# Stick-breaking attention scores turned to queries on partitions, with sums over later keys by a scan

### What is the reference?

```python
z = jnp.einsum('bhqd,bhkd->bhqk', qb, kf)
log_beta = jax.nn.log_sigmoid(z)
log_not = jnp.where(mask, log_beta - z, 0.0)
later = lax.cumsum(log_not, axis=3, reverse=True) - log_not
a = jnp.where(mask, jnp.exp(log_beta + later), 0.0)
return jnp.einsum('bhqk,bhkd->bhqd', a, vf)
```

### What does the change do?

The scores come out with queries on partitions (the operands of the two products change places, and the mask is turned). The buffer holds, for each of two heads, 128 keys for the first query block and 256 keys for the second. VectorE makes the softplus of the scores, sums it backward along the keys in one scan over both heads, with a bf16 multiplier that is 0 at each row's last key and 1 elsewhere, and subtracts the sums from the scores. TensorE turns the logits in six 128x128 transposes into the same PSUM banks, and ScalarE takes the exponential from there. Cut to its core:

```diff
-        neg_ones = sb("neg_ones", [P, P])
-        neg_later = sb("neg_later", [P, P])
+        keep_sum = sb("keep_sum", [P, 2 * (SEQ + P)], BF16)
...
+            row_ends = keep_sum[:].rearrange("p (h c) -> p h c", h=2)
+            nc.gpsimd.memset(row_ends[:, :, P - 1:P], 0.0).then_inc(consts_made, 1)
+            nc.gpsimd.memset(row_ends[:, :, ZW - 1:ZW], 0.0).then_inc(consts_made, 1)
...
             def a_part(p):
                 def f():
-                    act.wait_ge(logit_ready, p + 1)
-                    w1 = wk[p % 2][0]
-                    nc.scalar.activation(qT[:, 2 * p:2 * p + 2, :], w1[:, :, 0:SEQ], ACT.Exp)
-                    nc.scalar.activation(kT[:, 2 * p:2 * p + 2, 0:P], w1[:, :, SEQ:ZW], ACT.Exp).then_inc(a_exp, 1)
+                    act.wait_ge(a_turned, p + 1)
+                    nc.scalar.activation(qT[:, 2 * p:2 * p + 2, :], ps[:, 4:6, 0:SEQ], ACT.Exp)
+                    nc.scalar.activation(kT[:, 2 * p:2 * p + 2, 0:P], ps[:, 4:6, SEQ:ZW], ACT.Exp).then_inc(a_exp, 1)
...
-                H[Z_AT[p] + 7].append(a_part(p))
+                H[Z_AT[p] + 8].append(a_part(p))
...
-                    nc.vector.scalar_tensor_tensor(w2, z, 0.0, w1, ALU.max, ALU.add)
-                    nc.vector.scalar_tensor_tensor(w1, z, 0.0, w1, ALU.min, ALU.subtract).then_inc(sp_ready, 1)
+                        dve.wait_ge(a_turned, p - 1)
+                    nc.vector.scalar_tensor_tensor(w2, z, 0.0, w1, ALU.max, ALU.add).then_inc(sp_ready, 1)
+                    dve.wait_ge(sp_ready, p + 1)
+                    sums, terms = (w.rearrange("p h c -> p (h c)")[:, ::-1] for w in (w1, w2))
+                    link(nc.vector.tensor_tensor_scan(sums, keep_sum[:, ::-1], terms, 0.0, ALU.mult, ALU.add))
...
             def a_part(p):
                 def f():
-                    w1 = wk[p % 2][0]
-                    dve.wait_ge(sp_ready, p + 1)
-                    dve.wait_ge(later_done, p + 1)
-                    nc.vector.tensor_tensor(w1, w1, ps[:, 4:6, 0:ZW], ALU.add).then_inc(logit_ready, 1)
+                    w1, w2 = wk[p % 2]
+                    nc.vector.tensor_tensor(w2, ps[:, 4:6, 0:ZW], w1, ALU.subtract).then_inc(logit_ready, 1)
...
                 H[Z_AT[p] + 4].append(z_part(p))
-                H[Z_AT[p] + 6].append(a_part(p))
+                H[Z_AT[p] + 5].append(a_part(p))
...
                     if p:
-                        pe.wait_ge(logit_ready, p)
+                        pe.wait_ge(a_exp, p)
                     for i in range(2):
                         h, bank = 2 * p + i, ps[:, 4 + i, :]
-                        mm(bank[:, 0:SEQ], kT[:, h, 0:P], qT[:, h, :], start=True, stop=False)
+                        mm(bank[:, 0:P], qT[:, h, 0:P], kT[:, h, 0:P], start=True, stop=False)
                         mm(bank[:, 0:P], ident_bf[:], mask_bf[:], start=False, stop=True)
-                        mm(bank[:, SEQ:ZW], kT[:, h, P:SEQ], qT[:, h, P:SEQ], start=True, stop=False)
+                        mm(bank[:, P:ZW], qT[:, h, P:SEQ], kT[:, h, :], start=True, stop=False)
                         last = mm(bank[:, SEQ:ZW], ident_bf[:], mask_bf[:], start=False, stop=True)
...
-            def later_part(p):
-                def f():
-                    w2 = wk[p % 2][1]
-                    pe.wait_ge(sp_ready, p + 1)
+            def turn_logits(p):
+                def f():
+                    pe.wait_ge(logit_ready, p + 1)
                     for i in range(2):
-                        o = ps[:, 4 + i, :]
-                        mm(o[:, 0:SEQ], neg_later[:], w2[:, i, 0:SEQ], start=True, stop=False)
-                        mm(o[:, P:SEQ], neg_ones[:], w2[:, i, SEQ:ZW], start=False, stop=True)
-                        last = mm(o[:, SEQ:ZW], neg_later[:], w2[:, i, SEQ:ZW], start=True, stop=True)
-                    last.then_inc(later_done, 1)
+                        for blk in range(3):
+                            cols = slice(blk * P, (blk + 1) * P)
+                            last = nc.tensor.transpose(ps[:, 4 + i, cols], wk[p % 2][1][:, i, cols], ident[:])
+                    last.then_inc(a_turned, 1)
...
-                H[Z_AT[p] + 3].append(later_part(p))
+                H[Z_AT[p] + 4].append(turn_logits(p))
```

More of the change, by code:

```diff
@@ L183, in build_kernel @@
         o_done, o_copied, r_taken, o_ready = sem("o_done"), sem("o_copied"), sem("r_taken"), sem("o_ready")
-        z_done, z_ln, sp_ready, later_done, logit_ready, a_exp, head_done, head_kept, head_hi, head_lo = (
-            sem(n) for n in ("z_done", "z_ln", "sp_ready", "later_done", "logit_ready", "a_exp",
+        z_done, z_ln, sp_ready, logit_ready, a_turned, a_exp, head_done, head_kept, head_hi, head_lo = (
+            sem(n) for n in ("z_done", "z_ln", "sp_ready", "logit_ready", "a_turned", "a_exp",
                              "head_done", "head_kept", "head_hi", "head_lo"))
@@ L267, in _ @@
             pool.dma_start(wgu_f, wgu).then_inc(setup_loaded, 16)
-            nc.gpsimd.memset(neg_ones[:], -1.0).then_inc(consts_made, 1)
-            nc.gpsimd.memset(neg_later[:], -1.0).then_inc(consts_made, 1)
+            nc.gpsimd.memset(keep_sum[:], 1.0).then_inc(consts_made, 1)
             nc.gpsimd.memset(incl[:], 1.0).then_inc(consts_made, 1)
@@ L273, in _ @@
             nc.gpsimd.memset(reset_f, 1.0).then_inc(consts_made, 1)
-            pool.wait_ge(consts_made, 6)
+            pool.wait_ge(consts_made, 5)
             nc.gpsimd.memset(reset_f.rearrange("p (c t) -> p c t", t=CHUNK)[:, :, 0:1], 0.0).then_inc(consts_made, 1)
-            nc.gpsimd.affine_select(out=neg_later[:], in_=neg_later[:], compare_op=ALU.is_ge, fill=0.0, base=-1,
-                                    pattern=[[-1, P]], channel_multiplier=1).then_inc(consts_made, 1)
+            row_ends = keep_sum[:].rearrange("p (h c) -> p h c", h=2)
+            nc.gpsimd.memset(row_ends[:, :, P - 1:P], 0.0).then_inc(consts_made, 1)
+            nc.gpsimd.memset(row_ends[:, :, ZW - 1:ZW], 0.0).then_inc(consts_made, 1)
             nc.gpsimd.affine_select(out=incl[:], in_=incl[:], compare_op=ALU.is_ge, fill=0.0, base=0,
@@ L280, in _ @@
             nc.gpsimd.affine_select(out=mask_bf[:], in_=mask_bf[:], compare_op=ALU.is_ge, fill=0.0, base=0,
-                                    pattern=[[-1, P]], channel_multiplier=1).then_inc(consts_made, 1)
+                                    pattern=[[1, P]], channel_multiplier=-1).then_inc(consts_made, 1)
             pool.wait_ge(consts_made, 10)
@@ L628, in f @@
                     if p >= 2:
-                        act.wait_ge(a_exp, p - 1)
+                        act.wait_ge(logit_ready, p - 1)
                     ln_of_exp(wk[p % 2][0], ps[:, 4:6, 0:ZW], z_ln)
@@ L1021, in f @@
                     if p >= 2:
-                        dve.wait_ge(sp_ready, p)
-                    nc.vector.scalar_tensor_tensor(w2, z, 0.0, w1, ALU.max, ALU.add)
-                    nc.vector.scalar_tensor_tensor(w1, z, 0.0, w1, ALU.min, ALU.subtract).then_inc(sp_ready, 1)
+                        dve.wait_ge(a_turned, p - 1)
[3 more added lines that the diff above has]
+                    link(nc.vector.tensor_tensor_scan(sums, keep_sum[:, ::-1], terms, 0.0, ALU.mult, ALU.add))
                 return f
@@ L1391, in _ @@
             pe.wait_ge(rows_copied, STRIPE0["av"] + 3)
-            pe.wait_ge(logit_ready, SB_H // 2)
+            pe.wait_ge(a_exp, SB_H // 2)
             wide(O, 0, True, heads)
```

### What did one profiled run look like?

How to read it: one execution, slowest core, us unless ns; L and a number is a source line. 1 busy time by engine, 2 the same in 40 slices (tenths; PEclk the granted TensorE clock), 3 DMA queues, 4 the chain that set the end, 5 groups by cost and what they waited for, 6 DMA issues and landing times.

```text
span 2343.5 us, 31228 instructions
## 1 busy us (share of the span) xinstructions
PE 2271.4 (97%) x10336; PEld 1870.8 (80%) x10336; DVE 1746.3 (75%) x1679; ACT 1142.7 (49%) x1379; POOL 14.3 (1%) x34
## 2 busy tenths in 40 slices
PE   5799999999999999999999999999999999999997
PEld 3578878788888888888878888887888888888886
DVE  7889788897777778898896865669765445556656
ACT  3353466354454455444455545545444455544442
POOL 1000000000000000000000000000000000000000
PEclk8899999999999999999999999999999999999998
DMA  9989888788888888979988865676776555655563
GB/s 390 390 307 367 322 329 304 307 301 337 331 322 329 323 332 334 343 255 346 342 300 298 317 232 179 245 274 237 274 280 220 188 186 181 207 194 191 197 225 126
DMA packets 145689, 653.91 MB, mean 279 GB/s; under 512 B 16400, under 2 KB 16656, under 8 KB 115520
## 3 DMA queue, kind: packets, MB, share of 16 engines
q1 hardware_dynamic: 144000, 642.05, 74.8%
q0 software_dynamic: 1600, 10.69, 1.2%
HBM read 650.57 MB, written 2.10 MB: 279 GB/s over the span
## 4 chain that ended last, share of the span: by engine, by line
PE 91%; DVE 5%; DMA 3%; issue 1%; SPq 0%; ACT 0%; DVEq 0%; ACTq 0%
PE ps L1073 28%; PE ps L1074 28%; PE ps L1077 28%; DMA R<-in_mods 2%; PE ps L1111 2%; DVE w_lo L680 1%; DMA mod_w<-in_mods 1%; PE ps L1124 1%; DVE mod_w L685 1%; DVE X L745 1%; DVE stats L747 0%; DVE S L744 0%; PE ps L1218 0%; PE ps L1234 0%; DVE R L685 0%
## 5 line engine op out<-in xcount | busy, mean ns | idle before, releaser
L680 DVE TENSOR_TENSOR w_lo<-raw,w_hi 128x1024 fp32r<-128x1024 f32 x768 | 935.0, 1223 | 539.5 <-ACT w_hi L321 510.6
L1073 PE MATMUL ps<-w_hi,h_hi 128*128 128x512 f32 x3072 | 1217.4, 396 | 0.0
L1074 PE MATMUL ps<-w_hi,h_lo 128*128 128x512 f32 x3072 | 1204.1, 392 | 0.0
L321 ACT ACTIVATE w_hi<-raw 128x1024 fp32r<-128x1024 f32 x768 | 810.2, 1059 | 751.6 <-PE ps L1077 678.2
L1077 PE MATMUL ps<-w_lo,h_hi 128*128 128x512 f32 x3072 | 828.7, 390 | 1.8 <-DVE w_lo L680 1.8
L1073 PEld LDWEIGHTS ps<-w_hi,h_hi 128*128 128x128 f32 x3072 | 581.7, 189 | 125.4 <-issue 5.5
L1077 PEld LDWEIGHTS ps<-w_lo,h_hi 128*128 128x128 f32 x3072 | 578.2, 188 | 123.8 <-DVE w_lo L680 2.6
L1074 PEld LDWEIGHTS ps<-w_hi,h_lo 128*128 128x128 f32 x3072 | 582.3, 190 | 117.8 <-issue 0.7
L685 DVE SCALAR_TENSOR_TENSOR mod_w<-mod_w,cs 128x2048 f32<-128x2048 f32 x200 | 456.9, 2285 | 14.7 <-ACT cs L437 7.8
L978 DVE TENSOR_TENSOR h_lo<-R,h_hi 128x512 fp32r<-128x512 f32 x128 | 87.7, 685 | 10.8 <-ACT h_hi L589 10.8
L358 ACT ACTIVATE S<-ps,b1t 128x256 f32<-128x256 f32 x128 | 50.2, 475 | 85.1 <-PE ps L1111 85.1
(11 more groups left out here) (150 smaller groups left out, 667.3 us busy)
## 6 DMA issues: line engine op xcount, KB each, us to landing
raw<-in_tiles SPq DMA_DIRECT2D x768, 512.0 KB, 4.3
mod_w<-in_mods SPq DMA_DIRECT2D x200, 1024.0 KB, 6.6
R<-in_mods SPq DMA_DIRECT2D x16, 1024.0 KB, 11.1
R<-in_ln_rows POOLq DMA_DIRECT2D x8, 1024.0 KB, 7.4
G<-in_mods SPq DMA_DIRECT2D x4, 1024.0 KB, 11.2
S<-in_mods SPq DMA_DIRECT2D x4, 1024.0 KB, 13.3
X<-in_x_rows SPq DMA_DIRECT2D x1, 2048.0 KB, 11.0
S<-in_b_rows POOLq DMA_DIRECT2D x2, 1024.0 KB, 7.3
```

Source lines behind the costliest of these rows:

```text
L321: nc.scalar.activation(w_hi[:, slot, :], raw[:, slot, :], ACT.Copy).then_inc(hi_ready, 1)
L680: nc.vector.tensor_tensor(w_lo[:, slot, :], raw[:, slot, :], w_hi[:, slot, :].bitcast(F32), ALU.subtract)\
L1073: mm(dst, h_hi[:, kt, toks], w_hi[:, slot, c], start=start, stop=False, skip_group_check=more)
L1074: return mm(dst, h_lo[:, kt, toks], w_hi[:, slot, c], start=False, stop=False, skip_group_check=more)
```

### How fast was the old version?

| what | value |
|---|---|
| median of 3 runs | 2348.51 us (2348.31 to 2348.55) |
| profiled execution, time | 2345.26 us |
| profiled execution, span | 2343.5 us |
| TensorE busy | 2271.4 us (97%) |
| VectorE busy | 1746.3 us (75%) |
| ScalarE busy | 1142.7 us (49%) |
| share of TensorE in the chain that ended last | 91% |
| VectorE, one tile split (L680) | mean 1223 ns, 768 of them |
| ScalarE, one tile split (L321) | mean 1059 ns, 768 of them |

### What was predicted before the run?

The prediction took TensorE to bound the eight score stages, with ScalarE and VectorE waiting for it. From 2348.5 us, less 8.8 (products replaced) and 1.1 (old wait), plus 5.2 (new waits), it forecast 2343.8 us, range 2340.5 to 2346.8.

### Faster or slower?

The edit hardly moved the run time (-0.32%).

The change makes the kernel faster: 2339.08 us median (2336.45 to 2342.45, 7 runs) against 2346.45 us (2344.69 to 2348.55, 7 runs) for the kernel before. The ratio is 0.9968, with a 95% interval of 0.9959 to 0.9977. The medians lie 7.4 us apart, and the interval makes the saving 5.4 to 9.6 us. The time lies 1.4 us under the lower end of the forecast range, and the saving is larger than the 4.7 us that the sum gave.

The account below looks back on a forecast made before the run.

Parts of the forecast that it names:

- the sum: Whole kernel time: 2348.5 - 8.8 - 1.1 + 5.2 = 2343.8 us.
- The main cause: Eight score stages, TensorE: six fp32 transposes (0.77 us) replace products with ones (1.87 us), giving back 8.8 us.
- The old wait: TensorE's wait for the removed second VectorE operation disappears, giving back 1.1 us more.
- The step that failed: First, second, fourth, last pair: modulation row makes TensorE wait about 1.2 us, with restart 1.3, together 5.2 us.
- a restart: TensorE in four of the eight pairs: raises the wait from about 1.2 us to 1.3 us.
- VectorE's longer work: VectorE's scan takes about 1.66 us, against 0.95 for the operation replaced; 1.07 us to spare in the pair shown.
- The rival that a backward scan with a bf16 multiplier costs twice as much: VectorE's scan: 1.66 us more in each pair, time 2352.8 us; chance of slower 0.05.
- The idea that VectorE counts only through what is left before TensorE's turn: Stretch of eight pairs: scanning twice adds 9.3 us; leaving the scan out shortens it from 165.50 to 163.9 us.
- the starting point: Time of the kernel before, from which the forecast's terms were reckoned: 2348.5 us.

### Why the prediction missed

Two measures are used here. The stretch of the eight score pairs is the time from the last matmul of tile 431 to that of tile 480: 173.61 us before, 165.49 after, 8.1 less. A step is the time from the last matmul of one tile to that of the next: 2.72 us when no other work is hooked in between.

**The main cause, and it was seen rightly.** TensorE sets the pace where the change acts, and the change takes column time from it. The six fp32 products with matrices of -1 cost 1.81 us a pair, the six transposes in their place 0.70, by the steps of the weight stream (4.53 us against 2.72, and 3.42 against 2.72). The prediction read 1.87 and 0.77, each a little too long, which cancels: forecast for eight pairs were 8.8 us; measured were 8.9. Putting transposes in place of the products in the kernel before, with VectorE and ScalarE untouched and the sums left out, shortened the stretch of the eight pairs by 8.99 us, from 173.61 to 164.62, more than the 8.1 of the whole change, and gave the same ratio for the whole time, 0.9968 (0.9959 to 0.9978).

**The old wait.** The prediction also counted the wait of TensorE, once in the kernel before, for the second VectorE operation that the change removes. That it would go was right too: 1.1 us forecast, 0.88 measured, as the products' step in the second pair was 5.41 us and in the others 4.53.

**The step that failed: the new waits were put at 5.2 us, and cost 1.64.** The prediction reckoned that in four pairs (first, second, fourth, last), where VectorE has a modulation row of 2.28 us before its subtraction, TensorE would stand waiting 1.3 us each. TensorE's arrival was taken from the one pair that was looked at, the third, with bare tiles before the turn, and carried over to all four. In three of them TensorE has other work hooked in before the turn, as the timeline of the kernel after shows. VectorE's side was right in the first, second and fourth pair, where the logits come about 1.3 us after the bare tiles would have ended, and too short in the last. The first pair:

```profile
1352.16 2.28 DVE L683 SCALAR_TENSOR_TENSOR mod_w<-mod_w,cs 128x2048 f32<-128x2048 f32 x1
...
1354.03 1.03 PEld L1109 LDWEIGHTS ps<-ident,S 128*128 128x128 f32 x8
...
1354.37 0.95 DVE L1030 TENSOR_TENSOR R<-ps,R 128x768 f32<-128x768 f32 x1
...
1355.37 0.64 PEld L1361 LDWEIGHTS ps<-ident,R 128*128 128x128 f32 x6 [0.32 <-DVE R L1030]
```

Eight row transposes (L1109) stand between the tile and the turn, and TensorE then idles 0.32 us. The second pair, with nothing in between:

```profile
1368.22 2.28 DVE L683 SCALAR_TENSOR_TENSOR mod_w<-mod_w,cs 128x2048 f32<-128x2048 f32 x1
...
1371.42 1.76 DVE L1024 TENSOR_TENSOR_SCAN R<-keep_sum,R 128x768 f32<-128x768 bf16 x1
...
1374.36 0.95 DVE L1030 TENSOR_TENSOR R<-ps,R 128x768 f32<-128x768 f32 x1
...
1375.36 0.64 PEld L1361 LDWEIGHTS ps<-ident,R 128*128 128x128 f32 x6 [1.38 <-DVE R L1030]
```

Here the wait is what was forecast: 1.38 us idle, 1.18 by the step. The 0.1 us a pair that the forecast added for a restart no run shows: the step grew by less than TensorE idled. The fourth pair has eight row transposes two tiles before the turn, which hold TensorE back by 0.9 us and VectorE not, as the timeline shows no idle time of it from its softplus at 1407.82 to the end of the subtraction at 1414.91:

```profile
1407.82 0.95 DVE L1021 SCALAR_TENSOR_TENSOR R<-ps,R 128x768 f32<-128x768 f32 x1
...
1408.23 1.03 PEld L1109 LDWEIGHTS ps<-ident,S 128*128 128x128 f32 x8
...
1411.75 2.28 DVE L683 SCALAR_TENSOR_TENSOR mod_w<-mod_w,cs 128x2048 f32<-128x2048 f32 x1
...
1413.96 0.95 DVE L1030 TENSOR_TENSOR R<-ps,R 128x768 f32<-128x768 f32 x1
...
1414.96 0.64 PEld L1361 LDWEIGHTS ps<-ident,R 128*128 128x128 f32 x6 [0.43 <-DVE R L1030]
```

And in the last pair the value products of two heads (L1375, L1376) stand ahead of the turn, and those of two others a tile before, 1.36 us of TensorE's time each by the steps (4.08 - 2.72). VectorE too has more to do there: it takes the low part of two heads' output twice before the subtraction (L1036, 0.69 us each), which the prediction's sum left out, so that without the value products TensorE would have waited about 2.5 us. With them the logits, ready at 1497.78, are there before TensorE asks for them at 1498.13:

```profile
1489.50 0.69 DVE L1036 TENSOR_TENSOR h_lo<-R,h_hi 128x512 fp32r<-128x512 f32 x1
...
1492.63 0.41 PEld L1375 LDWEIGHTS ps<-R 128*128 128x128 f32 x2
...
1496.23 0.69 DVE L1036 TENSOR_TENSOR h_lo<-R,h_hi 128x512 fp32r<-128x512 f32 x1
...
1496.71 0.41 PEld L1375 LDWEIGHTS ps<-R 128*128 128x128 f32 x2
...
1496.83 0.95 DVE L1030 TENSOR_TENSOR R<-ps,R 128x768 f32<-128x768 f32 x1
...
1498.13 0.69 PEld L1361 LDWEIGHTS ps<-ident,R 128*128 128x128 f32 x6
```

The costs by the steps are 0.26, 1.18, 0.20 and 0 us, together 1.64; with the scan left out none of these waits was left, and the stretch was 1.72 us shorter. That TensorE's other work is what hides the waits was tried in the first and the last pair: with the turn moved ahead of the work at its own tile the stretch grew from 165.49 to 167.33 us, and TensorE idled 1.39 us in the first pair and 1.17 in the last. For the fourth pair it is read from the timeline alone. The hooks were all in the source and in the trace of the kernel before, as the row transposes of the first and the fourth pair there show; the schedule was read for VectorE and not for TensorE:

```profile
1354.71 1.03 PEld L1111 LDWEIGHTS ps<-ident,S 128*128 128x128 f32 x8
...
1409.87 1.03 PEld L1111 LDWEIGHTS ps<-ident,S 128*128 128x128 f32 x8
```

**VectorE's longer work.** The scan was put at 1.66 us from a forward scan of 2048 elements in 4.417 us; it took 1.757, so this size was nearly right. The rival that a backward scan with a bf16 multiplier costs twice as much did not come true. The idea that VectorE counts only through what is left before TensorE's turn was right and held in both directions: with the scan left out the stretch shortened by 1.72 us, and with the scan done twice it grew by 8.95, in seven of eight pairs, though each edit moved 14.1 us of VectorE's work. The Trainium skill says in "DVE: opcode table, instruction layouts, handler registers and perf-mode slots", section 6, that the built-in scan runs at half throughput. The trace agrees roughly: the scan took 1.757 us and the subtraction of the same 128x768 0.949 us, a ratio of 1.85.

**The sum.** The stretch: -8.9 - 0.88 + 1.64 = -8.1 us, where the prediction had -8.8 - 1.1 + 5.2 = -4.7. So the stretch became 3.4 us shorter than forecast: 3.6 us of waits did not come, and the other two terms were off by 0.1 and 0.2. Between the medians of the whole time, 2346.45 and 2339.08 us, the saving is 7.4, and 8.1 lies well within the interval of 5.4 to 9.6. The other part of the miss is the starting point, and that part is chance: the sum began from 2348.51 us, the median of three runs, and the kernel before stood at 2346.45 in seven (2346.55 in nineteen, from 2342.95 to 2350.58). Of the 4.7 us between 2343.8 and 2339.08 that is 2.1, and the larger saving is 2.7. The range of 2340.5 to 2346.8 was narrow for that: the seven runs of the changed kernel alone spread from 2336.45 to 2342.45.

**What moves outside the stretch is not put down to the change.** Up to tile 123 the six profiled executions of the kernel before, the changed kernel and its variants took 446.59 to 450.84 us, 448.39 before and 448.94 after, over code that is the same in all but a few constants set at the start. TensorE waits there for VectorE (34.5 us before one line in the kernel after) and once for a DMA (0.9 us). From tile 480 to tile 511 all six took 87.04 us.

### What carries over to other kernels?

When a long step is put on an engine that is not the bottleneck, work out for each place, not for one, when the bottleneck engine will ask for the result, with all the other work that it has queued ahead of that; in a kernel of hooks every pair is a different case. Work that is independent of the result and stands just ahead of the wait on the bottleneck engine hides the wait for nothing, as 1.84 us here show when it is put behind. For changes of a few microseconds read the trace by steps of the steady stream: here they repeated to 0.04 us where whole runs spread by 6.

### What did the hardware show that was not expected?

An fp32 transpose, in blocks of 128 columns with a weight load each, costs TensorE half as much per column as an fp32 product. The stream does twelve matmuls of 512 columns, on operands rounded to fp32r, in a step of 2.72 us, 0.44 ns a column. A pair's fp32 products have 2 x (256 + 128 + 128) = 1024 columns in 1.81 us, 1.77 ns a column, four times that; its transposes 768 columns in 0.70 us, 0.91 ns a column, twice that. The value products of two heads, fp32 products with 768 columns too, cost 1.36 us. The Trainium skill's "FP8 and Floating Point Precision", in "TensorE Precision Notes", says that true fp32 takes four passes through the array. For the products the steps agree, at 4.0 times the stream's price. So of the 1.11 us won in each pair 0.66 is the cheaper kind of fp32 work and 0.45 the smaller number of columns.
